# Small projections from fp32r halves, late modulation pieces in buffers of their own, log decays in PSUM, and the value projection inside the gated linear loop

### Which function is being tuned?

```python
# first block: modulation, state-space step sizes, feed-forward
shift, scale, gate = adaln(c, w_ada_ffn[i], b_ada_ffn[i])     # w_ada_ffn: 1024 x 3072
...
a = -jnp.exp(a_log.astype(jnp.float32))
y = ssd_chunked_scan(xs_f, dt, a, bm_f, cm_f) + d_skip.astype(jnp.float32)[:, None] * xs_f
...
# gated linear attention
def _mixer_gla(h, w_in, gate_w2, gate_b, norm_g, w_out):
    bn, s, _ = h.shape
    proj = jnp.matmul(h, w_in).astype(F32)
    ...
    q = heads(proj[..., :B_KW], B_DK) * (B_DK ** -0.5)
    k = heads(proj[..., B_KW:2 * B_KW], B_DK)
    v = heads(proj[..., 2 * B_KW:2 * B_KW + B_VW], B_DV)
    r = proj[..., 2 * B_KW + B_VW:2 * B_KW + 2 * B_VW]
    gl = proj[..., 2 * B_KW + 2 * B_VW:].reshape(bn, s, 2, B_RANK)
    gate_logit = jnp.einsum('bsnr,nrk->nbsk', gl, gate_w2.astype(F32)) + gate_b.astype(F32)[:, None, None, :]
    log_a = (jax.nn.log_sigmoid(gate_logit) / B_TAU).reshape(2, bn, s, B_HEADS, B_DK).transpose(0, 1, 3, 2, 4)
    o_f = _gla_chunked(q, k, v, log_a[0])
    o_b = _flip(_gla_chunked(_flip(q), _flip(k), _flip(v), _flip(log_a[1])))
    o = (o_f + o_b).transpose(0, 2, 1, 3)
    o = _rmsnorm(o, norm_g) * jax.nn.silu(r.reshape(bn, s, B_HEADS, B_DV))
    return jnp.matmul(o.reshape(bn, s, B_VW).astype(w_out.dtype), w_out)
```

### Which lines change?

The three 32-column projections are computed from fp32r halves of the weights and of the activations, so each product of 1024 by 32 is 48 matmuls (24 for the third, whose weights are the stationary side) in place of 32 (16). The four modulation pieces of `ffn_in` leave the weight ring for two buffers `ADG0` and `ADG1`, and their sums and the bias are taken a few blocks later. The log decays are written to PSUM with fewer waits in the chain, and two copies of `dsk` are made earlier. In the gated linear layer `b_r` comes before `b_v`; the Silu of `r` is taken once over all of it after the section; block 0 of `b_v` is computed ahead of the loop, and blocks 1 to 3 inside it, half a block in every second step of the first three heads, with the weight splits of `b_v` and of the first block of `b_out` in the loop as well. The root of each head's mean square is taken head by head.

```diff
+        Section("b_r", cols(b_in, B_R), 4),
         Section("b_v", cols(b_in, B_V), 4),
-        Section("b_r", cols(b_in, B_R), 4),
         Section("b_out", cols(a["b_w_out_2"][0], 0), 4),
         Section("mlp1_1", cols(a["mlp_w1_2"][1], 0), 16),
...
     NORM_OF = {s: n for n, s in EARLY.items()}
-    ADA_PLAN = {"ssm_out": (0, 1, 1, 1, 1, 0, 0, 0),
-                "ffn_in": (0, 0, 0, 1, 0, 1, 0, 1, 0, 1) + (0,) * 12}
+    ADA_PLAN = {"ssm_out": (0, 1, 1, 1, 1, 0, 0, 0)}
+    FFN_LOAD = {1: 20, 7: 21, 9: 22, 13: 23}
+    FFN_USE = {3: 20, 9: 21, 11: 22, 15: 23}
...
-        ADAG = ar("ADAG", 54, [P, D])
+        ADAG = ar("ADAG", 85, [P, D])
+        ADG = [ar("ADG0", 54, [P, 2 * D]), ar("ADG1", 22, [P, 2 * D])]
         XT = at("XT", 72, [P, 2, NT, 512])
...
+        WSH = [ar("WSH1", 88, [P, DT, NH], F32R), ar("WSH2", 89, [P, DT, NH], F32R), ar("WSH3", 92, [P, DT, NH], F32R)]
+        WSL = [ar("WSL1", 89, [P, DT, NH], F32R), ar("WSL2", 90, [P, DT, NH], F32R), ar("WSL3", 94, [P, DT, NH], F32R)]
+        wsh_ok, wsl_ok = sem("wsh_ok"), sem("wsl_ok")
...
+                if n >= 20:
+                    if n == 20:
+                        sp.wait_ge(w_used, SEC["w_out"].t0 + 4)
+                    elif n == 21:
+                        sp.wait_ge(w_used, SEC["ffn_in"].t0 + 4 + 4)
+                    else:
+                        sp.wait_ge(ada_used, n - 1)
+                    sp.dma_start(ADG[n % 2][:].rearrange("p (k c) -> p k c", k=2), ada_src(name, b))\
+                      .then_inc(ada_in[n % 2], 16)
+                    return
...
-                if b == 12:
+                if b == 18:
                     pe.wait_ge(rest_part, 3)
                     pe.wait_ge(mod1_ok, 1)
...
-            pool.wait_ge(mod0_ok, 1)
-            pool.wait_ge(n_hl, 8)
-            norm_pool(pool, "mix", mod_col(0), H)
             lo_section(SEC["xbc"])
...
+            def small_hi(n, w_):
+                act.activation(WSH[n][:], w_[:], ACT.Copy).then_inc(wsh_ok, 1)
+
...
+            def b_more(b):
+                if b == 2:
+                    act.wait_ge(dt_in, 16 * 6)
+                    small_hi(0, ws1)
+            split_section(act, split_hi, SEC["conv_b"], conv_b, extra=b_more)
...
             split_section(act, split_hi, SEC["ffn_in"], ffn_gate)
+            act.wait_ge(x_in, 16 * 3)
+            small_hi(1, ws2)
             split_section(act, split_hi, SEC["ffn_down"], None, extra=early_act(act, "final"))
...
-            def b_v(b, u, h, j):
+            def b_v(b):
                 tile_done(act, SEC["b_v"], b, 1)
-                act.activation(VT2[:, h, ds(b * COLS, COLS)], acc[:, out_slot(SEC["b_v"], u, h), 0:T], ACT.Copy)\
-                   .then_inc(acc_free, 1)
+                act.activation(VT2[:, :, b * COLS:b * COLS + COLS],
+                               pm[:, 3 if b else 0].rearrange("p (k c) -> p k c", k=NT), ACT.Copy).then_inc(acc_free, 2)
+
             def log_gate(q):
 
...
             split_section(act, split_hi, SEC["b_qk"], b_qk, extra=qk_more)
-            split_section(act, split_hi, SEC["b_v"], b_v, extra=v_more)
-            split_section(act, split_hi, SEC["b_r"], table_evac(SEC["b_r"], RG, ACT.Silu))
+            split_section(act, split_hi, SEC["b_r"], table_evac(SEC["b_r"], RG, ACT.Copy), extra=r_more)
+            act.preload_act_table_set("silu_and_others")
+            act.wait_ge(acc_free, SEC["b_r"].o0 + 4 + 8)
+            act.activation(RG[:], RG[:], ACT.Silu)
+            for h in range(2):
+                split_hi(act, SEC["b_v"], 1, 1, h)
 
...
                 act.wait_ge(hr2_ok, i + 1)
                 act.activation(HH[:, 4 * i:4 * i + 4], H[:, 4 * i:4 * i + 4], ACT.Copy).then_inc(n_hh, 4)
             act.preload_act_table_set("natural_log_exp_and_others")
+            b_v(0)
...
+                    b_v(h)
                     head_copy(h - 1)
-                elif h == 2 and p == 3:
-                    head_std(0)
+                elif h and p == 3:
+                    head_std(h - 1)
                 elif h == 3 and p == 2:
                     heads_hi(0)
+                if h < 3 and p > 1:
+                    split_hi(act, SEC["b_v"] if h < 2 else SEC["b_out"], (h + 2) % 4, (h + 2) % 4, p - 2)
             head_copy(3)
-            head_std(1)
...
+            head_std(3)
             heads_hi(1)
             split_section(act, split_hi, SEC["b_out"], None, extra=early_act(act, "ln1_1"))
...
+                elif n8 >= 20:
+                    v.wait_ge(ada_in[n8 % 2], 16 * (4 + (n8 - 20) // 2 + 1))
+                    r = ADG[n8 % 2][:]
...
+            def small_lo(n, w_):
+                v.wait_ge(wsh_ok, n + 1)
+                v.tensor_tensor(WSL[n][:], w_[:], WSH[n][:].bitcast(F32), ALU.subtract).then_inc(wsl_ok, 1)
+
...
+                c.link(v.tensor_copy(dsk[0:64, NH:], dsk[0:64, 0:NH:2]))
+                c.link(v.tensor_copy(dsk[64:P, NH:], dsk[64:P, 1:NH:2]))
 
             def log_decays():
                 v.wait_ge(ez, 1)
+                dp = pm[:, 2, P + 2 * NH:P + 4 * NH]
                 for tk in range(NT):
-                    c.link(v.scalar_tensor_tensor(dat[:, tk * NH:tk * NH + NH], series(0, 1)[:, tk * NH:tk * NH + NH], -1.0,
+                    c.tick(v.scalar_tensor_tensor(dp[:, tk * NH:tk * NH + NH], series(0, 1)[:, tk * NH:tk * NH + NH], -1.0,
                                                   dtb[:, NH:], ALU.mult, ALU.mult))
-                c.link(v.tensor_copy(DATH[:], dat[:]))
-                c.link(v.tensor_tensor(DATL[:], dat[:], DATH[:].bitcast(F32), ALU.subtract))
-                c.link(v.tensor_scalar(dtt[:], series(0, 1), 1e-37, None, ALU.max))
-                c.link(v.tensor_copy(dsk[0:64, NH:], dsk[0:64, 0:NH:2]))
-                c.link(v.tensor_copy(dsk[64:P, NH:], dsk[64:P, 1:NH:2]))
+                c.tick(v.tensor_scalar(dtt[:], series(0, 1), 1e-37, None, ALU.max))
+                c.wait()
+                c.tick(v.tensor_copy(DATH[:], dp))
+                c.tick(v.tensor_copy(dat[:], dp))
+                c.wait()
...
-                for n in SEC["ffn_in"].ada[b]:
-                    ada_rest(n - 8)
-                if b == 10:
+                if b in FFN_USE:
+                    ada_rest(FFN_USE[b] - 8)
+                if b == 16:
                     v.wait_ge(ada_used, 8 + 16)
                     v.nop().then_inc(rest_part, 1)
-                elif b == 15:
+                elif b == 20:
                     v.wait_ge(rest_sum, 3)
                     c.link(v.tensor_tensor(MOD[:, 40:48], pm[:, 3, 0:8], pc("b_ada_ffn", 16, 8), ALU.add))
                     v.nop().then_inc(mod3_ok, 1)
             split_section(v, split_lo, SEC["ffn_in"], ffn_up, extra=ffn_more)
             v.nop().then_inc(hid_ok, 1)
...
-                if b < 2:
-                    gate_lo(b + 2)
+                if b:
+                    gate_lo(b - 1)
+                if b == 3:
+                    gate_lo(3)
             split_section(v, split_lo, SEC["b_qk"], None)
-            split_section(v, split_lo, SEC["b_v"], None, extra=v_more)
             split_section(v, split_lo, SEC["b_r"], None, extra=r_more)
+            for h in range(2):
+                split_lo(v, SEC["b_v"], 1, 1, h)
 
             def half_of(ap):
...
+                if 3 <= g <= 12 and g % 4 in (0, 3):
+                    n_ = (g - 3) // 4
+                    split_lo(v, SEC["b_v"] if n_ < 2 else SEC["b_out"], (n_ + 2) % 4, (n_ + 2) % 4, (g + 1) % 4)
                 if h and p == 2:
...
-            def small_tok(w_, src, done):
-
+            def small_tok(n, done):
+
+                pe.wait_ge(wsl_ok, n + 1)
                 for tk in range(NT):
+                    o_, tc = pm[:, 2, tk * NH:tk * NH + NH], slice(tk * P, tk * P + P)
                     for k in range(DT):
-                        m = pe.matmul(pm[:, 2, tk * NH:tk * NH + NH], src[:, k, tk * P:tk * P + P], w_[:, k],
-                                      start=k == 0, stop=k == DT - 1)
+                        pe.matmul(o_, HH[:, k, tc], WSH[n][:, k], start=k == 0, stop=False)
+                        pe.matmul(o_, HH[:, k, tc], WSL[n][:, k], start=False, stop=False)
+                        m = pe.matmul(o_, HL[:, k, tc], WSH[n][:, k], start=False, stop=k == DT - 1)
                 m.then_inc(done, 1)
-            pe.wait_ge(full_ok, FULL["mix"])
-            pe.wait_ge(dt_in, 16 * 6)
-            small_tok(ws1, H, dt_p)
+            small_tok(0, dt_p)
             pe_section(pe, SEC["conv_a"], hrhs)
...
-                    pe.wait_ge(full_ok, FULL["ln2_0"] - 8)
-                    pe.wait_ge(x_in, 16 * 3)
+                    pe.wait_ge(wsl_ok, 3)
                     for k in range(DT):
-                        m = pe.matmul(pm[0:NH, 3, 0:T], ws3[:, k], X[:, k], start=k == 0, stop=k == DT - 1)
+                        pe.matmul(pm[0:NH, 3, 0:T], WSH[2][:, k], HH[:, k], start=k == 0, stop=False)
```

(99 more changed lines are left out.)

4 lines of the change are left out of this document (1 added, 3 removed).

### What did one profiled run look like?

How to read it: one execution, slowest core, us unless ns; L and a number is a source line. 1 busy time by engine, 2 the same in 40 slices (tenths; PEclk the granted TensorE clock), 3 DMA queues, 4 the chain that set the end, 5 groups by cost and what they waited for, 6 DMA issues and landing times.

```text
span 1520.9 us, 27248 instructions
## 1 busy us (share of the span) xinstructions
PE 1404.4 (92%) x10967; PEld 1360.6 (89%) x10967; DVE 999.6 (66%) x1777; ACT 772.5 (51%) x1216; POOL 407.2 (27%) x344
## 2 busy tenths in 40 slices
PE   4999999988999899999988889999999977999997
PEld 3889999978989899999978879999998977999997
DVE  5778887746767755579665558965474566976442
ACT  3433565575355333466673545664354644656333
POOL 1546774312501000028472400750005000200000
PEclk9898999999999999999999999999999999999999
DMA  9944543233745764655310005555553500465540
GB/s 354 373 157 134 182 152 111 88 107 111 262 154 167 242 194 153 193 161 158 121 56 2 1 1 167 165 182 180 192 169 113 169 26 29 139 195 192 169 138 28
DMA packets 202486, 223.83 MB, mean 147 GB/s; under 512 B 7608, under 2 KB 197723, under 8 KB 200317
## 3 DMA queue, kind: packets, MB, share of 16 engines
q1 hardware_dynamic: 201072, 220.67, 45.1%
q10 hardware_dynamic: 1293, 1.47, 0.3%
HBM read 221.07 MB, written 1.05 MB: 146 GB/s over the span
## 4 chain that ended last, share of the span: by engine, by line
PE 78%; DVE 8%; ACT 6%; issue 3%; POOL 3%; DMA 2%; SPq 0%; ACTq 0%; DVEq 0%; POOLq 0%
PE acc L606 18%; PE acc L608 18%; PE acc L607 18%; PE acc L704 2%; PE acc L537 2%; POOL H L1037 1%; PE acc L538 1%; PE acc L544 1%; ACT whi L464 1%; DMA raw<-in_w_ffn_in 1%; DVE wlo L474 1%; DMA XIN<-in_x 1%; PE acc L711 1%; POOL AM L1270 1%; PE pm L2455 1%
## 5 line engine op out<-in xcount | busy, mean ns | idle before, releaser
L464 ACT ACTIVATE whi<-raw 128x1024 fp32r<-128x1024 f32 (+2 forms) x380 | 379.7, 1030 | 244.5 <-PE acc L608 193.5
L606 PE MATMUL acc<-HH,whi 128*128 128x256 f32 x1664 | 477.0, 287 | 18.7 <-issue 7.6
L608 PE MATMUL acc<-HH,wlo 128*128 128x256 f32 x1664 | 471.4, 283 | 0.0
L607 PE MATMUL acc<-HL,whi 128*128 128x256 f32 x1664 | 471.0, 283 | 0.0
L474 DVE TENSOR_TENSOR wlo<-raw,whi 128x1024 fp32r<-128x1024 f32 (+2 forms) x288 | 335.3, 1195 | 189.3 <-ACT whi L464 187.3
L474 POOL TENSOR_TENSOR wlo<-raw,whi 128x1024 fp32r<-128x1024 f32 x92 | 226.5, 2480 | 745.8 <-ACT whi L464 709.0
L606 PEld LDWEIGHTS acc<-HH,whi 128*128 128x128 f32 x1664 | 316.6, 190 | 25.3 <-issue 12.7
L607 PEld LDWEIGHTS acc<-HL,whi 128*128 128x128 f32 x1664 | 316.9, 190 | 0.3 <-issue 0.2
L608 PEld LDWEIGHTS acc<-HH,wlo 128*128 128x128 f32 x1664 | 316.3, 190 | 0.0
L606 PE MATMUL acc<-HIDH,whi 128*128 128x256 f32 x688 | 196.0, 285 | 5.6 <-ACT whi L464 2.2
L608 PE MATMUL acc<-HIDH,wlo 128*128 128x256 f32 x688 | 195.4, 284 | 0.0
(11 more groups left out here) (554 smaller groups left out, 2546.7 us busy)
## 6 DMA issues: line engine op xcount, KB each, us to landing
raw<-in_mlp_w SPq DMA_DIRECT2D x64, 1024.0 KB, 5.2
raw<-in_w_in SPq DMA_DIRECT2D x36, 1024.0 KB, 5.3
raw<-in_w_ffn_in SPq DMA_DIRECT2D x22, 1024.0 KB, 5.3
raw<-in_a_w_in SPq DMA_DIRECT2D x16, 1024.0 KB, 5.7
raw<-in_b_w_in SPq DMA_DIRECT2D x12, 1024.0 KB, 5.3
raw<-in_w_ada_mix SPq DMA_DIRECT2D x8, 1024.0 KB, 5.8
ADR<-in_w_ada_ffn SPq DMA_DIRECT2D x8, 1024.0 KB, 11.4
raw<-in_w_ssm_out SPq DMA_DIRECT2D x8, 1024.0 KB, 5.1
```

What stands on the lines that cost most here:

```text
L464: act.activation(whi[:, (s.t0 + 2 * u + h) % 4, 0:k], raw[:, place(s, b, u) % 4, 0:k, h * P:h * P + P], ACT.Copy).then_inc(hi_ready, 1)
L606: pe.matmul(acc[:, q, 0:T], whi[:, slot, i], hh, start=first and i == 0, stop=False)
L607: pe.matmul(acc[:, q, 0:T], whi[:, slot, i], hl, start=False, stop=False)
L608: m = pe.matmul(acc[:, q, 0:T], wlo[:, slot, i], hh, start=False, stop=final and i == k - 1)
```

### What were the times without the change?

| | |
|---|---|
| median of three runs | 1520.75 us (1513.93 to 1524.55) |
| profiled execution, its own time | 1522.63 us |
| its span | 1520.9 us |
| mean granted TensorE clock | 0.968 |
| TensorE busy | 1404.4 us (92%) |
| VectorE, ScalarE, GpSimd busy | 999.6, 772.5, 407.2 us |
| chain that ended last | TensorE 78%, VectorE 8%, ScalarE 6%, GpSimd 3%, DMA 2% |

### What did the forecast say?

TensorE was taken to bound the kernel (92% of the span), so only its idle time, clock and own work count. Terms 5 + 2.5 + 1.5 + 7 = 16 us took 1520.75 to 1505 us, range 1490 to 1519.

### Faster or slower?

The edit saved 1.4% of the run time.

| | before | after |
|---|---|---|
| median (runs) | 1522.65 us (4) | 1501.7 us (4; 1495.32 to 1502.5) |
| ratio of the runs, 95% interval | | 0.9855 [0.9824, 0.9886] |
| profiled execution, its span | 1522.63, 1520.9 us | 1501.94, 1500.2 us |
| mean granted TensorE clock | 0.968 | 0.970 |
| TensorE busy | 1404.4 us (92%) | 1402.9 us (94%) |

A forecast was written before the change was run, and what follows sets the result against it.

The forecast's parts named there:

- four places: Feed-forward modulation pieces 5 us, small projections 2.5, log decays 1.5, value projection 7: 16 us saved together.
- Modulation pieces: Feed-forward section: weights come late behind four pieces in the weight ring; own buffers return about 5 of 5.7 us idle.
- Value projection: Gated linear layer: blocks moved ahead of and into the gated loop save 6 us, or 7 with a fuller clock.
- the tiles: Gated loop: six value tiles, 17 us of work, about 9 hidden in TensorE's waits, so 8 us charged.
- the splits in the loop: Gated loop: six weight splits on VectorE inside it cost 2 us.
- the serial start: Ahead of the gated loop: ScalarE's Silu and two table loads cost 3 us.
- a tile can fill only the waits next to it, so about 9 of the 17 are hidden: Gated loop, TensorE idle 14.6 us: six tiles of 2.9 us, 17 us in all, hide only about 9.
- Log decays: First tile of the next section: TensorE waits 4.1 us; the shorter VectorE chain gives back 1.5.
- Small projections: Three 32-column projections from halves: first saves 3.5 us, second costs 2, third gains 1; 2.5 us saved together.
- the first: First small projection: 3.5 us wait for GpSimd's copy goes; 16 more products cost 2 to 4, offset by clock, set to zero.
- The second: Second small projection: computing it from halves costs 2 us.
- The third: Third small projection: computing it from halves gains 1 us.

### Why was the prediction right in sign and range, and where its terms missed?

It forecast 16 us less, from idle time of TensorE in four places, and 1505 us with a range of 1490 to 1519. Measured: 21 us less, 1501.7 us. **The main cause is the value projection inside the gated linear loop: with it put back alone as a section of its own, the kernel took 1512.6 us, 11 of the 21 us. The modulation pieces in buffers of their own are the second: with them put back alone in the weight ring, 1508.2 us, 6.5 us.** The rest of the gain is at the start of the kernel, up to the second modulation sums: 9.5 us, of which the stage behind gave 3 back.

By stages of the two profiled executions, which differ by 20.7 us: 6.5 us in the first two stages, 7.1 in the feed-forward stretch, 3.2 lost around the second small projection, 10.2 from the third block of queries and keys to the output projection.

*Modulation pieces, 5 us forecast, 6.5 to 7 measured.* The mechanism, weight blocks that wait behind the pieces, was right. TensorE idled 5.8 us in 56 and ScalarE waited 20.3 us for weight blocks; after, neither does. ScalarE's wait in the kernel before:

```profile
ACT whi L464 <- DMA raw<-in_w_ffn_in: 20.3, 7, 5.1
```

The whole feed-forward stretch went from 178.7 to 171.5 us, and with the pieces put back it took 178.6, so a part of the loss lies outside the window that was summed.

*Value projection, 6 to 7 us forecast, 9 (stage) to 11 (time) measured.* The sum was 25 us for the old section, less 6 for the block ahead of the loop, 8 for the tiles and 2 for the splits in the loop, and 3 for the serial start. Measured, the section took 26.05 us, the block 5.7, and the loop grew by 10.4. With 1.3 for the serial start that leaves 8.6 us, and the r section, now first, took 23.0 us in place of 23.6. The term that was mis-sized is the serial start: from the last product of the r section to the first exponential the kernel took 1.7 us before and 8.7 after, of which 5.7 are the block, so Silu and the table loads cost about 1.3 us and not 3. A table load takes 1.28 us in the trace, and the copy behind it starts 1.30 us after it started. The Trainium skill, "ScalarE: Activation LUTs", section "What ACT_TABLE_LOAD costs", gives 1283 ns and a drain of about 1380 ns for each switch; the load agrees, and of the drain this trace shows nothing.

The old section took 26 us for four blocks of 5.7 us. TensorE idled 1 us of it, and its first 6.65 us ran at a clock of 0.74 (window of the kernel before, below).

```profile
1167.35:1174.00 6.65, 6.65 (x44) 6.65 (x44) 2.96 (x3) 1.99 (x3) 1.28 (x2) 0.74 0.26 73
```

That fall is no part of the gain. It comes behind the fp32 products of the gate logits whichever section follows, or else at the start of the loop: the changed kernel with only the log decays put back ran the first 6.6 us of its r section at 0.74 and its loop in 77.7 us, the changed kernel ran them at 1.00 and its loop in 79.4, and the stage took 126.8 and 126.9 us. Why it falls in one place or the other no run shows. Without it, the loop grew by about 8.7 us.

The loop's growth was near the forecast 10 us, but the step "a tile can fill only the waits next to it, so about 9 of the 17 are hidden" took tiles and splits as terms that add, and they don't. With the tiles' products cut to an eighth the loop takes 80.4 us, with the in-loop splits cut to an eighth 76.7, with both 69.8, against 79.4 in the changed kernel (77.7 where the clock fell ahead of it). Taken in the order of the forecast, the tiles cost 6.9 us in the loop and 8.4 in the stage (8 forecast) and the splits on top 1 to 2.7 (2 forecast). Taken in the other order, the splits cost 10.7 us and the tiles on top nothing. Of those 10.7 us, 4.5 are more idle time of TensorE (15.9 to 20.4 us), since the splits stand on the chain through ScalarE and VectorE, and 6.2 are the same 356 instructions at a clock of 0.87 in place of 0.95. With the tiles back in these waits the clock is 0.96. The Trainium skill, "TensorE: Matmul & The Clock Gate", section "HAM oscillation — how this bites in real kernels", says that gaps in TensorE's work bring its clock down; this pair of runs agrees, with 20.4 us of gaps at 0.87 against 12.3 at 0.96.

*Log decays, 1.5 us forecast.* This step, that the shorter chain gives back 1.5 of the 4.1 us for which TensorE waited, failed. The whole wait went, and with it the low clock that had followed it; the shorter chain alone is not what removed it. In the kernel before, VectorE and GpSimd stood as follows (timeline, 107.09 to 112.7 us):

```profile
107.09 4.73 POOL L474 TENSOR_TENSOR wlo<-raw,whi 128x1024 fp32r<-128x1024 f32 x2 [0.57 <-ACT whi L464]
...
107.21 0.42 DVE L1852 SCALAR_TENSOR_TENSOR dat<-pm,dtb 128x32 f32<-128x32 f32 x2
107.66 1.88 DVE L1854 CAST DATH<-dat 128x64 fp32r<-128x64 f32 x1
109.57 2.33 DVE L1855 TENSOR_TENSOR DATL<-dat,DATH 128x64 fp32r<-128x64 f32 x1
```

Two steps of 64 elements per partition with all operands in SBUF took 1.88 and 2.33 us beside two GpSimd splits, which ended at about 109.5 and at 111.82 us, each just ahead of the end of the step beside it. The two instructions right ahead of them, with one input in PSUM and the first split already running, took 0.42 us together. The Trainium skill, "SBUF — State Buffer", section "Who interferes with whom", says that a VectorE copy or cast in a two-port mode and a GpSimd instruction block each other for a whole instruction, and that a VectorE instruction with two SBUF inputs contends with a GpSimd instruction that reads SBUF. The trace agrees, as the same two took 0.19 and 0.23 us where no split ran, in the changed kernel with the old log decays. And the windows of the kernel before show what the wait did to the clock:

```profile
107.00:112.50 5.50, 4.07 (x35) 3.86 (x33) 5.26 (x8) 2.00 (x3) 4.73 (x2) 1.00 0.59 191
112.50:118.00 5.50, 2.86 (x13) 2.89 (x14) 5.23 (x14) 2.15 (x3) 3.97 (x2) 0.56 0.63 194
118.00:123.42 5.42, 5.42 (x41) 5.42 (x39) 5.42 (x15) 0.70 (x2) 0.73 (x1) 0.81 0.63 193
```

The kernel after ran from 95.5 to 113.86 us at 1.00. A part of the low clock only moved: the kernel after ran the next 11.14 us, the modulation sums, at 0.69, and its second stage took 3 us more than before. And it was not the log decays alone: with them put back the kernel took 1501.3 us, and with the modulation step put back in front of the chain 1499.9, neither with this wait. Either suffices; that both together bring the wait back is argued from the kernel before, which differs in its first projection too, and wasn't tried.

*Small projections, 2.5 us forecast.* For the first, the forecast held: the wait of 3.5 us went, and with plain fp32 put back its stage lost 4.8 us, 3.7 of them from the projection on. The clock during it did not stay up, as had been allowed for, and read 0.65 against 0.63. The second was priced at 2 us and cost more. Its products took 7.3 us in place of 3.5 to 4.0; at 0.11 us each, the price of full clock, 48 would take 5.3 us, and they ran at 0.71. Against the kernel before it cost 3.2 us, against the changed kernel with plain fp32 put back 5.5, because there the clock stayed full around it; it was 0.86 with the halves and 0.90 in the kernel before. The third gained 0.9 us on its own, against 1 forecast, and 2.5 in its stage, where the clock behind the gate logits was lower with plain fp32. With all three in plain fp32 again the kernel took 1500.2 us: no gain of this part of the change shows in the time.

The first projection and the log decays were forecast to save 5 us together and the first two stages saved 6.5. The terms that missed lay on both sides, and what was left was 5 us more than forecast. That the sum came so near is in part luck, since tiles and splits were priced by a rule that the runs contradict and the log decays by a cause that alone changes nothing.

### What carries over to other kernels?

Work put into a loop that a chain through other engines paces can be free for TensorE, and can pay for itself by holding its clock, but only while that chain has the waits: here the tiles cost nothing with the weight splits in the loop and 7 to 8 us without them. Don't add the prices of two things that fill the same waits: cut each, and both. When a stretch of low clock goes, look whether it turned up elsewhere before counting it as gained. And before a chain is made shorter, see whether its long steps are long by themselves or stand behind another engine.

### What did the runs show that was not expected?

- Here a plain fp32 product of 32 columns is recorded as two TensorE instructions. The 16 products of the second projection took 3.49 us at full clock in the run with the small projections put back, 0.22 us each; the three fp32r products that replace one are 0.11 us apart, so the halves cost 0.33 us.
- TensorE with 15 us less to do in a loop of 80 us was no faster: 60.0 us busy at a clock of 0.87 against 67.0 at 0.96.
- VectorE instructions of 128x64 with all operands in SBUF took 0.2 us where no GpSimd split ran and 1.3 to 2.3 us beside one.
- Between the gate logits and the first steps of the loop the clock fell once, at one of two places. In the changed kernel and in the three that have the same code there, the stage took 126.7 to 126.9 us either way.
